# The lead-in of a decoder layer: square-root table, turned rows, gate product and the order of the first chunk's products

## The chip, the core and the metric

The kernel runs on one core of one Trainium2 chip. The metric is the device time of one execution in microseconds (us). A core has engines that run beside each other and wait for one another through semaphores: TensorE (PE in the profile, its weight loads PEld) multiplies into the PSUM banks, VectorE (DVE) and ScalarE (ACT) work element by element, GpSimd (POOL) does next to nothing here, and SyncE (SP) issues the transfers between device memory and the on-chip buffers.

## What is computed

One decoder layer in float32 for 256 prompt tokens and 32 sample tokens (8 sequences of 4), 288 in all, with a model width of 1024. Only its beginning is touched here:

```python
xn = rmsnorm(hp, norm1[i])                       # x * rsqrt(mean(x*x) + eps) * weight
mq, mk, mv, mo, mi, mf, aq, ak, av, ga, gb = split_proj(xn, w_in[i])   # one product, 10760 columns
...
ig = mi + b_igate                                # 4 columns: input gates of 4 heads
lf = log_sigmoid(mf + b_fgate)                   # 4 columns: forget gates
```

The results feed a matrix-memory branch (mLSTM) and a windowed attention branch. After them come an output projection, a mixture of 32 experts, an embedding gate and a last norm. The branches, the experts and everything behind the projection are the same before and after.

## The kernel before

The tokens lie in three tiles, t = 0 and 1 with 128 prompt rows each and t = 2 with the 32 sample rows (`ROWS`). The order of work on each engine is the order in which the code for that engine is written; nothing reorders it.

**Lead-in.** SP issues the loads of `h` (three tiles, line 362), of the constants `ca` (line 363), of the norm weights, the gate weights `wif` and the gate biases (lines 364 to 366), and then the first four chunks of `w_in` into `wraw` (line 371). ACT waits until all three tiles of `h` are there, and for each tile squares the rows with a running sum (line 469) and takes a root (line 471). DVE divides the sum (line 500), takes the reciprocal (502) and scales the rows into `xn` (503), for the three tiles in a row. TensorE turns `xn` by eight 128-column pieces per tile into PSUM (line 407; the matrix `ident` that this needs lies in `ca`). All three tiles go through the same two banks, `psG[:, 0]` and `psG[:, 1]`, so that tile t waits for DVE to have emptied what tile t-1 left there. DVE multiplies by the norm weights on the way out, two halves per tile, into `xT` (line 509).

**Gates.** TensorE multiplies the gate weights with all 288 columns of `xT`, eight products over the eight k-tiles into one bank (line 413): 36 weight columns, of which 4 and 4 are gates. DVE adds the biases (line 552) and works on the rows between the chunks of the projection: `forget_rows` (557 to 559), exponential and logarithm on ACT (479, 481), and a scan spread over the next 17 chunks.

**Projection.** 15 blocks of columns, cut into 42 chunks of 128x2048 weights (`CHUNKS`). Each prompt product is made of three: with x = xhi + xlo and w = whi + wlo, it is xhi*whi + xhi*wlo + xlo*whi. For chunk 0 ACT makes `whi` (line 473) and then `xhi` (476), DVE makes `xlo` (517) and `wlo` (355); for later chunks DVE makes both `whi` (354) and `wlo` (355) in `prepare(n)`, one chunk ahead of TensorE, in two buffers. Per chunk TensorE issues 24 products of 128x512 (line 429) and then eight products of the 32 sample rows in four column groups of the array, 32 columns each (line 433, `psT2`). SP loads chunk n once chunk n-4 has been multiplied, and issues a piece of the cache copies after every second chunk.

Of the kernel before, what the change touches and what calls it, by code (L numbers as in the profile page):

```python
# [34 lines left out]
P = 128  # L35
# [103 lines left out]
def lay_out(x):  # L139
# [11 lines left out]
    a["w_gates"] = np.concatenate([wg[:, :, 0:MH], np.zeros((P, KT, 32 - MH), np.float32), wg[:, :, MH:2 * MH]], 2)  # L151
# [46 lines left out]
def layer(nc, x_prompt, x_sample, cache_k0, cache_v0, cache_k1, cache_v1, cache_k2, cache_v2, w_in, w_pa, w_pb,  # L198
# [110 lines left out]
    wif = zaw[:, :, :].rearrange("p a b -> p (a b)")[:, 0:KT * GC].rearrange("p (k c) -> p k c", k=KT)  # L309
    bif = sb(st, "bif", [GC, 1])  # L310
    xn = zaflat[:, 0:3 * D].rearrange("p (t n) -> p t n", t=3)
    sq = zaflat[:, 3 * D:4 * D]
    ss = sb(st, "ss", [P, 3])
# [4 lines left out]
    psG = pb(st, "psG", [P, 2, 512])  # L318

# [5 lines left out]
    s_whi0 = sem(st, "s_whi_first")  # L325
# [31 lines left out]
    with nc.Block() as block:  # L357

        @block.sync
        def _(sp):  # L360
            for t, src in enumerate((x_prompt[0, 0:P], x_prompt[0, P:SEQ], x_sample.rearrange("b t d -> (b t) d"))):
                sp.dma_start(h[0:ROWS[t], t, :], src).then_inc(s_hload, 16)
# [35 lines left out]
        def _(pe):  # L398
            pe.wait_ge(s_c, 16)
            for t in range(3):  # L400
                pe.wait_ge(s_xn, t + 1)
                for half in range(2):
                    if t >= 1:
                        pe.wait_ge(s_xT, 2 * (t - 1) + half + 1)
                    for q in range(4):
                        k = 4 * half + q
                        last = pe.transpose(psG[:, half, q * P:q * P + ROWS[t]], xn[0:ROWS[t], t, k * P:(k + 1) * P],
                                            ident[0:ROWS[t], 0:ROWS[t]])
# [8 lines left out]
            for n, (i, z0, w, k0, nk) in enumerate(CHUNKS):  # L417
                pe.wait_ge(s_lo, n + 1)
# [44 lines left out]
        def _(act):  # L463
            for t in range(3):
                act.wait_ge(s_hload, 48)
# [7 lines left out]
            act.activation(whi[:, 0, :], wraw[:, 0, :], ACT.Copy).then_inc(s_whi0, 1)  # L473
# [3 lines left out]

            act.wait_ge(s_row, 1)
            act.activation(tmp, tmp, ACT.Exp).then_inc(s_rowa, 1)
            act.wait_ge(s_rowa, 1)  # L480
# [14 lines left out]
        def _(dve):  # L495
            link = Chain(dve)
            for t in range(3):
# [6 lines left out]
            dve.wait_ge(s_small, 48)  # L504
            for t in range(3):
                R = ROWS[t]
                for half in range(2):
                    dve.wait_ge(s_tr, 2 * t + half + 1)
                    dve.tensor_tensor(xT[:, 4 * half:4 * half + 4, t * P:t * P + R],
                                      psG[:, half, :].rearrange("p (q n) -> p q n", q=4)[:, :, 0:R],  # L510
# [3 lines left out]
            dve.wait_ge(s_xs, 2)  # L514
# [4 lines left out]
            def prepare(n):  # L519
# [6 lines left out]
                else:  # L526
                    dve.wait_ge(s_whi0, 1)
# [20 lines left out]
            for n in range(AHEAD):  # L548
                prepare(n)
            dve.wait_ge(s_gp, 1)  # L550
            for c in range(2):
# [1730 lines left out]
```

## Time and profile before

| what | value |
|---|---|
| median of 3 runs | 1573.91 us (1573.23 to 1575.18) |
| the profiled execution's own time | 1573.83 us |
| its span in the trace | 1572.0 us |
| TensorE busy / DVE / ACT | 1467.6 / 644.1 / 218.5 us |
| the lead-in, to the first product of chunk 0 | 22.48 us |
| the first product of chunk 1 | 29.14 us |

A timeline row gives the start in the span, the duration of the row (from the start of its first instruction to the end of its last), engine, line, operation, what it writes and reads, shape and count, and in brackets how long the engine had been idle before it and what released it. A row's name is that of the tile's storage: `za` stands for `xn` and for the dump of the squares, `zaw` for the gate weights, `ca` for the constants. A float32 product appears as two records; a `whi`, `wlo`, `xhi`, `xlo` product as one. Records of products overlap in the trace, since a product's record reaches past the start of the next; what counts is the distance from start to start.

### The profile page before, as it was taken

To read this page: it belongs to the slowest core of one execution; us is meant where nothing else is said; L and a number is where in the kernel's file an instruction comes from. 1 tells how busy PE (TensorE), PEld (TensorE's weight loads), DVE (VectorE), ACT (ScalarE), POOL (GpSimd) and SP (SyncE) were. 2 spreads that over 40 slices of the span, in tenths; PEclk is the share of its full clock that TensorE was granted. 3 is DMA by queue.
4 is the path that set the end of the run, shared out by engine and by line. 5 is a ranking of instruction groups with operands and counts; after the bars stand their busy time and mean duration, and the time that the engine had idled before them with its cause. 6 is when DMAs were issued, how large, how long until landed. Compare 5 with 4: busy or idle time off the path is not lost. (4 is left out here: it accounts for less than half of the span.)

```text
span 1572.0 us, 20163 instructions
## 1 busy us (share of the span) xinstructions
PE 1467.6 (93%) x8083; PEld 699.2 (44%) x8083; DVE 644.1 (41%) x1041; ACT 218.5 (14%) x395; POOL 0.3 (0%) x5
## 2 busy tenths in 40 slices
PE   6999999968879999999999999999999999999977
PEld 4777777655544443333333333333333333333333
DVE  5555565353356231433333323324333333333343
ACT  3101110231210020111111101101111111011022
POOL 0000000000000000000000000000000000000000
PEclk9999999988989999999999999999999999999988
DMA  5888888698999958999999999999999999999950
GB/s 196 307 314 318 319 319 315 258 358 350 417 390 392 415 226 339 397 429 429 429 427 429 429 429 427 429 428 429 428 429 429 428 429 429 428 428 428 429 207 31
DMA packets 70624, 584.30 MB, mean 372 GB/s; under 512 B 6124, under 2 KB 8656, under 8 KB 42800
## 3 DMA queue, kind: packets, MB, share of 16 engines
q1 hardware_dynamic: 65192, 574.13, 89.4%
q10 hardware_dynamic: 5384, 9.48, 1.7%
q8 instruction: 37, 0.61, 0.1%
q14 instruction: 11, 0.09, 0.0%
HBM read 569.91 MB, written 67.80 MB: 406 GB/s over the span
## 5 line engine op out<-in xcount | busy, mean ns | idle before, releaser
L1898 PE MATMUL eG<-ring,hBT 128*64 128x512 f32 x1008 | 262.6, 599 | 2.6 <-DMA ring<-w 2.6
L1898 PE MATMUL eL<-ring,hBT 128*64 128x512 f32 x1008 | 259.0, 592 | 0.0
L1940 PE MATMUL eY<-ring,hBT 128*64 128x512 f32 x1024 | 233.9, 598 | 22.0 <-ACT hBT L1980 22.0
L2049 DVE SCALAR_TENSOR_TENSOR h<-eS,rgg,h 128x512 f32<-128x512 f32 (+1 forms) x192 | 135.0, 743 | 208.8 <-PE eS L1924 205.0
L2022 DVE TENSOR_SCALAR xT<-eG 128x512 f32<-128x512 f32 x32 | 22.1, 692 | 302.0 <-PE eL L1898 302.0
L1898 PEld LDWEIGHTS eL<-ring,hBT 128*64 128x64 f32 x1008 | 72.4, 137 | 143.9 <-issue 143.9
L429 PE MATMUL psT<-whi,xhi 128*128 128x512 f32 x336 | 136.0, 405 | 0.0
L1940 PEld LDWEIGHTS eY<-ring,hBT 128*64 128x64 f32 x1024 | 67.9, 136 | 144.5 <-issue 114.9
L429 PE MATMUL psT<-wlo,xhi 128*128 128x512 f32 x336 | 131.7, 392 | 0.0
L429 PE MATMUL psT<-whi,xlo 128*128 128x512 f32 x336 | 130.8, 389 | 0.0
L1898 PEld LDWEIGHTS eG<-ring,hBT 128*64 128x64 f32 x1008 | 66.0, 136 | 130.1 <-issue 119.5
L355 DVE TENSOR_TENSOR wlo<-wraw,whi 128x2048 fp32r<-128x2048 f32 x42 | 96.3, 2292 | 1.4
L354 DVE CAST whi<-wraw 128x2048 fp32r<-128x2048 f32 x41 | 50.3, 1228 | 108.3 <-PE psT L433 108.1
L1874 PE MATMUL eA<-zg,selU 128*64 128x512 f32 x396 | 90.6, 592 | 1.6 <-DVE selU L2011 1.6
L1989 ACT ACTIVATE xT<-xT 128x512 f32<-128x512 f32 x32 | 20.2, 631 | 468.2 <-DVE xT L2022 468.2
L1924 PE MATMUL eS<-yS,selT 128*128 128x512 f32 x192 | 71.6, 454 | 3.6 <-DVE yS L2035 2.7
L429 PEld LDWEIGHTS psT<-whi,xhi 128*128 128x128 f32 x336 | 63.0, 187 | 26.0 <-issue 13.5
L429 PEld LDWEIGHTS psT<-whi,xlo 128*128 128x128 f32 x336 | 63.1, 188 | 13.9
L429 PEld LDWEIGHTS psT<-wlo,xhi 128*128 128x128 f32 x336 | 63.1, 188 | 11.7
L1924 PEld LDWEIGHTS eS<-yS,selT 128*128 128x128 f32 x192 | 29.1, 190 | 81.2 <-issue 75.5
L1976 ACT ACTIVATE selT<-eB 128x384 fp32r<-128x384 f32 x32 | 15.7, 491 | 281.6 <-PE eS L1924 281.6
L1874 PEld LDWEIGHTS eA<-zg,selU 128*64 128x64 f32 x396 | 28.4, 137 | 58.0 <-issue 56.0
(424 smaller groups left out, 1289.6 us busy)
## 6 DMA issues: line engine op xcount, KB each, us to landing
ring<-w SPq DMA_DIRECT2D x190, 2048.0 KB, 19.2
wraw<-w_in SPq DMA_DIRECT2D x42, 1024.0 KB, 6.8
k_s<-cache_k SPq DMA_DIRECT2D x8, 2040.0 KB, 10.4
v_s<-cache_v SPq DMA_DIRECT2D x8, 2040.0 KB, 31.8
ring<-CT ACTq DMA_DIRECT2D x8, 1024.0 KB, 14.2
C_s<-ring SPq DMA_DIRECT2D x8, 1024.0 KB, 13.4
k_s<-cache_k SPq DMA_DIRECT2D x4, 2032.0 KB, 9.8
v_s<-cache_v SPq DMA_DIRECT2D x4, 2032.0 KB, 9.7
```

The source lines that it names most:

```text
L354: return (lambda: dve.tensor_copy(high, raw), lambda: dve.tensor_tensor(low, raw, high.bitcast(F32), ALU.subtract))
L355: lambda: dve.tensor_tensor(low, raw, high.bitcast(F32), ALU.subtract))
L429: last = pe.matmul(ps[:, c, :], a[:, k0 + k, t * P:(t + 1) * P], b[:, k, c * 512:(c + 1) * 512], start=(k0 + k == 0 and a is xh and b is w ...
L1874: last = pe.matmul(pA[64 * c:64 * c + 64, :], selU[:, t, 0:CAP], x2[:, t, c * 512:(c + 1) * 512], start=(t == 0), stop=(t == 2))
L1898: last = pe.matmul(ps[64 * hh:64 * hh + 64, :], xgT[:, k % 4, (k // 4) * CAP:(k // 4 + 1) * CAP], src[:, c, col:col + 512], start=False, s ...
L1924: pe.matmul(pSc[c][:, :], selT[:, t * P:(t + 1) * P], yS[:, c, :], start=True, stop=True).then_inc(S["sc"], 1)
L1940: last = pe.matmul(pY[64 * hh:64 * hh + 64, :], acT[:, k % 4, (k // 4) * CAP:(k // 4 + 1) * CAP], ring[:, c, col:col + 512], start=False, ...
L1976: act.activation(selT, pB[:, 0:3 * P], ACT.Copy).then_inc(S["selT"], 1)
L1989: act.activation(sg, glu, ACT.Sigmoid, scale=ALPHA).then_inc(S["sg"], 1)
L2022: dve.tensor_scalar(glu, pG[:, :], LIMIT, None, ALU.min).then_inc(S["glu"], 1)
L2049: dve.scalar_tensor_tensor(out=x, in0=pSc[c][0:R, :], scalar=rgg[0:R, t:t + 1], in1=x, op0=ALU.mult, op1=ALU.add).then_inc(S["acc"], 1)
```

## The change

- ACT: a root of one column (of `vaug`, ones) is taken at the very start, so that the table with the root is loaded first. The first tile of `h` has a semaphore of its own (`s_h0`).
- DVE: the order is norm of tiles 0 and 1, output of tile 0, norm of tile 2, outputs of tiles 1 and 2. Each tile is turned into two banks of its own (`psN`: `psG`, `psT1`, `psT0`), and TensorE no longer waits for the output of the tile before.
- Gates: the weights are laid out with 32 columns per k-tile instead of 36, and k-tile k goes to column group k mod 4, so that four partial sums of two k-tiles each lie on four times 32 partitions of one bank. ACT copies them to `gparts`, and two small products with the 0/1 matrix `expert` add them up into `psG[:, 1]`.
- Chunk 0: first the eight sample products, then eight products xhi*whi, then the two gate sums, then eight xlo*whi, then eight xhi*wlo. DVE prepares chunk 1 before it turns to the gate rows; from chunk 2 on all stands as before.

```diff
+            act.wait_ge(s_aug, 1)
+            act.activation(rs[:, 2:3], vaug[:, 0, 0, MD:MD + 1], ACT.Sqrt)
             for t in range(3):
-                act.wait_ge(s_hload, 48)
+                act.wait_ge(s_hload if t else s_h0, 32 if t else 16)
...
             act.wait_ge(s_w[0], 16)
-            act.activation(whi[:, 0, :], wraw[:, 0, :], ACT.Copy).then_inc(s_whi0, 1)
+            act.activation(whi[:, 0, :], wraw[:, 0, :], ACT.Copy).then_inc(s_xs, 1)
...
+            act.wait_ge(s_gp, 1)
+            act.wait_ge(s_ss, 3)
+            act.activation(gparts, psG[:, 0, 0:TOK], ACT.Copy).then_inc(s_rowa, 1)
```

```diff
                 for half in range(2):
-                    if t >= 1:
-                        pe.wait_ge(s_xT, 2 * (t - 1) + half + 1)
...
-                        last = pe.transpose(psG[:, half, ...
+                        last = pe.transpose(psN[t][:, half, ...
...
             for k in range(KT):
-                last = pe.matmul(psG[0:GC, 0, 0:TOK], wif[:, k, :], xT[:, k, :], start=(k == 0), stop=(k == KT - 1))
+                g = k % 4
+                last = pe.matmul(psG[32 * g:32 * g + 32, 0, 0:TOK], wif[:, k, :], xT[:, k, :],
+                                 start=(k < 4), stop=(k >= 4), skip_group_check=True)
             last.then_inc(s_gp, 1)
-            pe.wait_ge(s_xs, 4)
+            pe.wait_ge(s_w[0], 16)
+            for k in range(nk):
+                for g in range(4):
+                    pe.matmul(psT2[32 * g:32 * g + 32, 0:w // 4], xT[:, k, SEQ:TOK], ...
+            pe.wait_ge(s_xs, 3)
+            first_products(xhi, whi, True)
+            pe.wait_ge(s_rowa, 1)
+            for c in range(2):
+                last = pe.matmul(psG[32 * c:32 * c + MH, 1, 0:TOK], CAc("expert")[:, c * MH:(c + 1) * MH], gparts,
+                                 start=True, stop=True, skip_group_check=True)
+            last.then_inc(s_gp, 1)
+            pe.wait_ge(s_xs, 5)
+            first_products(xlo, whi, False)
+            pe.wait_ge(s_lo, 1)
+            first_products(xhi, wlo, False).then_inc(s_free, 1)
```

```diff
-            for t in range(3):
+            def normed(t):
...
+            normed(0)
+            normed(1)
+            dve.wait_ge(s_small, 48)
+            turned(0)
+            normed(2)
+            turned(1)
+            turned(2)
...
-            for n in range(AHEAD):
+            for n in range(AHEAD + 1):
                 prepare(n)
-            dve.wait_ge(s_gp, 1)
+            dve.wait_ge(s_gp, 2)
```

On TensorE, from the start of the program to the end of chunk 0, before (`psG<-ca,za` is the turning of the rows, `psG<-xT,zaw` the gate product; the three kinds of row at line 429 repeat for 21 more rows, and then come the sample rows, line 433):

```order
L407 MATMUL psG<-ca,za 128x128 x16
L407 MATMUL psG<-ca,za 128x32 x8
L413 MATMUL psG<-xT,zaw 36x288 x8
L429 MATMUL psT<-whi,xhi 128x512
L429 MATMUL psT<-wlo,xhi 128x512
L429 MATMUL psT<-whi,xlo 128x512
```

The same stretch of TensorE in the changed kernel, where `psT<-wraw,xT` is the sample rows and `psG<-za,ca` is the sum of the gate parts:

```order
L407 MATMUL psG<-ca,za 128x128 x8
L407 MATMUL psT<-ca,za 128x128 x8
L407 MATMUL psT<-ca,za 128x32 x8
L414 MATMUL psG<-xT,zaw 32x288 x8
L432 MATMUL psT<-wraw,xT 32x256 x8
L424 MATMUL psT<-whi,xhi 128x512 x8
L439 MATMUL psG<-za,ca 4x288 x2
L424 MATMUL psT<-whi,xlo 128x512 x8
L424 MATMUL psT<-wlo,xhi 128x512 x8
```

The sample rows have moved ahead of chunk 0's other products, and those that need `xlo` and `wlo` to the end. On DVE, from the first norm to the splits of chunk 1, before (`ss` and `rs` the norm, `za<-h,rs` the scaled rows, `xT` the outputs of the turned rows, `grow` the gate rows):

```order
L500 TENSOR_SCALAR ss<-ss 32x1
L502 RECIPROCAL rs<-ss 32x1
L503 TENSOR_SCALAR za<-h,rs 32x1024
L509 TENSOR_TENSOR xT<-psG,cols 128x4x128 x4
L509 TENSOR_TENSOR xT<-psG,cols 128x4x32 x2
L517 TENSOR_TENSOR xlo<-xT,xhi 128x8x128 x2
L355 TENSOR_TENSOR wlo<-wraw,whi 128x2048
L552 TENSOR_SCALAR grow<-psG,bif 4x288 x2
L354 CAST whi<-wraw 128x2048
L355 TENSOR_TENSOR wlo<-wraw,whi 128x2048
```

The same stretch of DVE in the changed kernel:

```order
L547 TENSOR_TENSOR xT<-psG,cols 128x4x128 x2
L538 TENSOR_SCALAR ss<-ss 32x1
L540 RECIPROCAL rs<-ss 32x1
L541 TENSOR_SCALAR za<-h,rs 32x1024
L547 TENSOR_TENSOR xT<-psT,cols 128x4x128 x2
L547 TENSOR_TENSOR xT<-psT,cols 128x4x32 x2
L563 TENSOR_TENSOR xlo<-xT,xhi 128x8x128 x2
L357 TENSOR_TENSOR wlo<-wraw,whi 128x2048
L356 CAST whi<-wraw 128x2048
L357 TENSOR_TENSOR wlo<-wraw,whi 128x2048
L597 TENSOR_SCALAR grow<-psG,bif 4x288 x2
```

The norm of the sample rows now stands behind the output of tile 0, and the gate rows behind both splits of chunk 1.

## Rows read from the trace of the kernel before

**Rows 1.** Windows: stretch, length, busy time of each engine (instructions), PEclk, DMA.
```profile
60.00:300.00 240.00, 240.00 (x1726) 180.82 (x1725) 136.03 (x120) 24.40 (x41) 0.00 (x0) 1.00 0.84 309
...
480.00:1500.00 1020.00, 989.25 (x4600) 364.17 (x4598) 365.87 (x631) 119.64 (x215) 0.00 (x0) 1.00 0.98 414
```

**Rows 2.** Waits of the DMA queue, 0 to 300 us: total, times, longest.
```profile
SPq L371 <- PE psT L433: 243.6, 38, 22.9
```

**Rows 3.** Timeline of the lead-in up to the gate product, all engines.
```profile
0.73 1.28 ACT L469 ACT_TABLE_LOAD   x1 [0.73 <-PEq L2274]
...
6.10 1.06 ACT L469 ACTIVATE za<-h 128x1024 f32<-128x1024 f32 x1 [4.08 <-DMA h<-x_sample]
...
7.26 1.28 ACT L471 ACT_TABLE_LOAD   x1
...
8.56 0.20 ACT L471 ACTIVATE ss<-ss 128x1 f32<-128x1 f32 x1
8.67 1.04 ACT L469 ACTIVATE za<-h 128x1024 f32<-128x1024 f32 x1
...
9.83 0.15 DVE L500 TENSOR_SCALAR ss<-ss 128x1 f32<-128x1 f32 x1
...
9.90 1.94 PE L407 MATMUL psG<-ca,za 128*128 128x128 f32 x8 [9.90 <-DVE za L503]
...
10.46 0.75 DVE L503 TENSOR_SCALAR za<-h,rs 128x1024 f32<-128x1024 f32 x1
...
11.58 1.89 ACT L473 ACTIVATE whi<-wraw 128x2048 fp32r<-128x2048 f32 x1
...
12.56 1.27 DVE L509 TENSOR_TENSOR xT<-psG,cols 128x512 f32<-128x512 f32 x2
...
13.38 2.57 PE L407 MATMUL psG<-ca,za 128*128 128x128 f32 x12 [1.54 <-DVE xT L509]
13.86 1.06 ACT L476 ACTIVATE xhi<-xT 128x1024 fp32r<-128x1024 f32 x1 [0.39 <-DVE xT L509]
...
16.77 0.29 DVE L509 TENSOR_TENSOR xT<-psG,cols 128x128 f32<-128x128 f32 x1 [0.49 <-PE psG L407]
```

**Rows 4.** Landings after issue: tile 0 (issued 0.73), `ca` (2.12), chunk 0 (4.04).
```profile
DMA to landing us min/median/max: 3.3/3.3/3.3
...
DMA to landing us min/median/max: 5.3/5.3/5.3
...
DMA to landing us min/median/max: 6.4/6.4/6.4
```

**Rows 5.** Timeline from the gate product to chunk 1, all engines.
```profile
17.11 5.43 PE L413 MATMUL psG<-xT,zaw 128*36 128x288 f32 x16 [0.38 <-DVE xT L509]
...
17.17 2.36 DVE L517 TENSOR_TENSOR xlo<-xT,xhi 128x1024 fp32r<-128x1024 f32 x2
...
19.45 2.28 DVE L355 TENSOR_TENSOR wlo<-wraw,whi 128x2048 fp32r<-128x2048 f32 x1
19.52 0.18 PEld L413 LDWEIGHTS psG<-xT,zaw 128*36 128x36 f32 x1 [0.30 <-issue]
19.96 2.05 PEld L413 LDWEIGHTS psG<-xT,zaw 128*36 128x36 f32 x9 [0.25 <-issue]
22.48 0.19 PEld L429 LDWEIGHTS psT<-whi,xhi 128*128 128x128 f32 x1 [0.46 <-issue]
22.59 1.03 DVE L552 TENSOR_SCALAR grow<-psG,bif 4x288 f32<-4x288 f32 x2 [0.86 <-PE psG L413]
...
23.63 1.23 DVE L354 CAST whi<-wraw 128x2048 fp32r<-128x2048 f32 x1
...
28.14 1.07 PE L433 MATMUL psT<-wraw,xT 128*32 128x256 f32 x16
...
29.14 0.50 PE L429 MATMUL psT<-whi,xhi 128*128 128x512 f32 x1
```

**Rows 6.** Timeline of TensorE, 462 to 469 us.
```profile
465.70 3.78 PE L1432 MATMUL pX<-za,xT 128*128 128x512 f32 x4 [4.75 <-DMA za<-w_pa]
```

More of the change, by code:

```diff
@@ L312, in layer @@
     sq = zaflat[:, 3 * D:4 * D]
+    gparts = sq[:, 0:TOK]
     ss = sb(st, "ss", [P, 3])
@@ L412, in _, with first_products @@
             for k in range(KT):
-                last = pe.matmul(psG[0:GC, 0, 0:TOK], wif[:, k, :], xT[:, k, :], start=(k == 0), stop=(k == KT - 1))
+                g = k % 4
+                last = pe.matmul(psG[32 * g:32 * g + 32, 0, 0:TOK], wif[:, k, :], xT[:, k, :],
+                                 start=(k < 4), stop=(k >= 4), skip_group_check=True)
             last.then_inc(s_gp, 1)
-            pe.wait_ge(s_xs, 4)
+            def first_products(a, b, first):
+                nk = CHUNKS[0][4]
+                wide = lambda x: x[:, 0, :].rearrange("p (k n) -> p k n", k=nk)
+                for t, ps in enumerate((psT0, psT1)):
+                    for c in range(MW // 512):
+                        for k in range(nk):
+                            last = pe.matmul(ps[:, c, :], a[:, k, t * P:(t + 1) * P], wide(b)[:, k, c * 512:(c + 1) * 512],
+                                             start=first and k == 0, stop=False)
+                return last
+            _, _, w, _, nk = CHUNKS[0]
+            pe.wait_ge(s_w[0], 16)
+            for k in range(nk):
+                for g in range(4):
+                    pe.matmul(psT2[32 * g:32 * g + 32, 0:w // 4], xT[:, k, SEQ:TOK],
+                              wraw[:, 0, :].rearrange("p (k n) -> p k n", k=nk)[:, k, g * w // 4:(g + 1) * w // 4],
+                              start=(k == 0), stop=False)
+            pe.wait_ge(s_xs, 3)
[9 more added lines that the diff above has]
+            first_products(xhi, wlo, False).then_inc(s_free, 1)
             for n, (i, z0, w, k0, nk) in enumerate(CHUNKS):
+                if n == 0:
+                    continue
                 pe.wait_ge(s_lo, n + 1)
@@ L503, in _, with turned @@
                 dve.tensor_scalar(xn[0:R, t, :], h[0:R, t, :], rs[0:R, t:t + 1], None, ALU.mult).then_inc(s_xn, 1)
-            dve.wait_ge(s_small, 48)
-            for t in range(3):
+            def turned(t):
                 R = ROWS[t]
@@ L547, in _ @@
             AHEAD = NW - 1
-            for n in range(AHEAD):
+            for n in range(AHEAD + 1):
                 prepare(n)
-            dve.wait_ge(s_gp, 1)
-            for c in range(2):
-                dve.tensor_scalar(grow[:, c, :], psG[32 * c:32 * c + MH, 0, 0:TOK], bif[32 * c:32 * c + MH, :], None, ALU.add)
+            dve.wait_ge(s_gp, 2)
+            link.many(*[dve.tensor_scalar(grow[:, c, :], psG[32 * c:32 * c + MH, 1, 0:TOK], bif[32 * c:32 * c + MH, :], None, ALU.add)
+                        for c in range(2)])
             dve.wait_ge(s_c, 16)
```

25 lines of the change are left out of this document (13 added, 12 removed).

## The prediction

> **What bounds the kernel now.** I read the windows first. From 60 to 300 us TensorE is busy 240.00 of 240.00 us [rows 1]: the projection is a stream of products without a gap, and from 480 to 1500 us it is busy 989 of 1020 us with the DMA engines at 0.98. The change touches neither stretch. It touches what stands ahead of the stream, so the question is when the stream starts and whether a start that is earlier is passed on to the end. The waits of the DMA queue answer the second part: SP waited 38 times, 243.6 us in all, for the sample products of a chunk [rows 2], so the transfers behind the fourth chunk are paced by TensorE and not by the clock on the wall. I take it that whatever chunk 1 gains is passed on whole.
>
> The mark that I follow is therefore the first product of chunk 1, at 29.14 us [rows 5]; from there on both kernels do the same. Up to it the timeline shows a chain of single steps: TensorE idles until 9.90, turns rows with a gap until tile 2, multiplies the gates from 17.11 to 22.48 and then needs 6.66 us for chunk 0 (24 products from 22.48 to 28.14, sample rows from 28.14 to 29.14) [rows 3, 5].
>
> **The start of the gate product.** Before, it is 17.11. I walk the changed order with the durations of the trace.
>
> The first tile's chain is no longer on the path. Its rows are there at 0.73 + 3.3 = 4.0 us [rows 4], the table load (0.73 to 2.01) now is the one with the root, and the load at 7.26 is gone. From the start of a square to the start of the scaled rows it takes 10.46 - 8.67 = 1.79 us without a load between, and the scaling 0.75 [rows 3]: tile 0 is ready at 6.6. But the matrix for turning lies in `ca`, issued at 2.12 and landing 5.3 us later [rows 4]: TensorE turns tile 0 from 7.4, eight pieces in 1.94 us [rows 3], halves ready at about 8.5 and 9.4.
>
> The second tile waits for both remaining loads. The square at 6.10 was released by the sample rows [rows 3], so tile 1's square starts at 6.10 as tile 0's did before, and its rows are scaled at 6.10 + 1.79 + 0.75 = 8.64. Here the removed table load pays: before, one tile's rows were ready at 9.75, now two tiles' are at 8.64.
>
> From there DVE carries the chain. Its next step is the output of tile 0, which also needs the norm weights, the gate weights and the biases. Their landing stands in no row; they were issued between `ca` and chunk 0, which landed at 7.4 and 10.44 [rows 4], and are 164 KB (128 x 328 floats) ahead of chunk 0's 1024, so a seventh of that distance: 7.8, before the 8.64. At the far end, 10.44, this would cost 1.7. Output of tile 0: a half takes 1.27 / 2 = 0.64 [rows 3]; the first runs from 8.7 to 9.3, the second from 9.4 to 10.05. Norm of tile 2: from the division to the start of the scaling 10.46 - 9.83 = 0.63 [rows 3], ACT's root in it, then 0.75: 11.5. ACT's square of that tile was done long before, and TensorE has turned tile 1 by 11.3 without waiting for DVE, since the banks are separate. Output of tile 1: 1.27, to 12.8; tile 2 is turned meanwhile (12 pieces took 2.57 [rows 3], eight narrow ones less than two thirds of that). Output of tile 2: twice 0.29 [rows 3], to 13.4. The gate product started 0.05 behind it before, so now at **13.5, 3.6 us earlier**.
>
> **Gate product and sample rows.** Before, sixteen records from 17.11 to 22.48. Weight loads up to 19.52 stand 0.48 apart, and the nine from 19.96 on take 2.05 us, 0.24 apart [rows 5]: the spacing halves, so TensorE ran at 1.2 GHz for its first 2.85 us of products and at 2.4 GHz from 19.96 (the PEclk column says 1.00 for all of it; the spacing decides). What it did before it rose: turning rows with short gaps, then 2.85 us of gate products. Now the eight products go to four column groups. The nearest row is line 433: sixteen records of 256 columns in four groups took 1.07 us, 1.00 to the next product [rows 5], which is four rounds side by side and not sixteen in a row. Four rounds of the gate product are then 4 x 0.48 = 1.92 us at the low level (0.97 at the high one), 13.5 to 15.4. If the clock rises 2.85 us after the first gate product as before, that is 16.35. The sample rows cost 1.00 at the high level; from 15.4 to 16.35 half the rate does 0.47 of it, the rest ends at 16.9.
>
> **Chunk 0.** 24 products in 5.66 us are 1.89 per eight [rows 5]. xhi*whi: 16.9 to 18.8. It needs ACT's three copies: the low root of tile 2 ends at 10.5, the chunk has landed at 4.04 + 6.4 = 10.44 [rows 4], `whi` takes 1.89 and each `xhi` 1.06 [rows 3], the second not before tile 1's output at 12.8: done at 14.5, no wait. The copy of the gate parts (288 columns, so less than the 1.06 of 1024) follows at 15.7 and is over before 16.8, under the sample rows and the first eight products; if that cover were gone it would cost its full length, at most 1.06. Gate sums: two products of 288 columns, no row of that shape. Side by side they are two rounds of 0.24, one after the other four, 0.49 to 0.97; a change between full and narrow products costs about 0.1 (28.14 to 29.14 is 1.00 for four rounds of 0.21 to 0.24, line 433). I take 0.7, nearer to side by side, as line 433 shows that: to 19.5. xlo*whi to 21.4, xhi*wlo to **23.25**.
>
> DVE must keep up: `xlo` from 14.5, 2.36, to 16.9; `wlo` 2.28, to 19.15; `whi` of chunk 1 1.23 and its `wlo` 2.28, to 22.7 [rows 5]. Each is ready when TensorE asks (19.5, 21.4, 23.25), the last with 0.55 to spare. The gate rows' biases (1.03 [rows 5]) now come behind that; ACT's exponential waits for them, and no product does until the scan ends, many chunks later. DVE then has 29.9 - 22.7 = 7.2 us until chunk 2 for these and one more pair of splits (3.5), so chunk 2 isn't late either.
>
> **Sum.** Chunk 1 starts at 23.25 in place of 29.14: **5.9 us earlier**. By parts: 3.6 from the start of the gate product, 3.4 from the gate product (5.37 to 1.92), less 0.47 for sample rows at the low level, less 0.7 for the sums. The profiled execution took 1573.83, 0.08 under the median, so 1573.9 - 5.9 = 1568.0.
>
> **A rule weighed.** In the row, the load at 7.26 takes 1.28 and the root starts at 8.56, 0.02 behind its end [rows 3]. The Trainium skill (ScalarE: Activation LUTs, What ACT_TABLE_LOAD costs) adds a drain of about 1.38 us, 2.66 for a switch. The trace doesn't agree: there is no room for a drain. By the page's price the removed load would be worth 1.4 us more, an estimate, and the forecast 1566.6; I go by the row.
>
> **Rivals.**
> 1. *The clock rises later.* What precedes the gate product now is denser turning and then shorter products. If the low level holds for 5.7 us instead of 2.85 (twice the row), half of the difference is lost: 1.4 us, 1569.4. For it: one execution shows one moment only. Against: the products follow each other as closely as before.
> 2. *The clock is up already at the gate product*, because the rows are now turned from 7.4 to 11.3 almost without a gap. Then 1.4 less on TensorE, but DVE holds chunk 1 until 22.7: 6.4 earlier, 1567.5. Against: before, eight turns ran from 9.90 and twelve from 13.38 in 2.57 us, and the gate product still started at the low level [rows 3, 5]. The Trainium skill (TensorE: Matmul & The Clock Gate, Part 4: PE-mode transpose) says that turning rows doesn't count towards the higher clock; the trace agrees as far as it goes.
> 3. *The column groups of the gate product don't run side by side.* Sixteen records as before, 5.4 us: 3.6 of the sum is left less 0.7 for the sums, about 2.9, 1571.0. Line 433 speaks against it.
> 4. *The gain is absorbed later.* The first transfer that TensorE waits for long is `w_pa`, 4.75 us ahead of 465.70 [rows 6]. Were it bound to a fixed time, nothing would be left: 1573.9. Against: it stands on SP's queue behind the projection's own transfers, which TensorE paces.
> 5. *Slower: the low clock holds through the whole first chunk.* The work from 13.5 on (0.97 + 1.00 + 5.66 + 0.6) is 8.2 us at the high level and 16.4 at the low: 29.9, past 29.14. With another 2.85 us of low clock in chunk 1, half of it lost: 2.2 us slower, 1576.1. It decides once the low level lasts for more than about 14.6 us from the first gate product. Against: 2.85 in the trace.
>
> **How the numbers follow.** Forecast 0.57 (1567 to 1569; the three runs shown spread by 2 us, and my chain has a dozen steps good to 0.05 each), rival 1 0.20, rival 2 0.09, rival 3 0.05, rival 4 0.06, rival 5 0.03. Predicted is the likeliest, 1568.0. The range holds the forecast and rivals 1 and 2, widened by the spread of the runs, to just under rival 3's time: 1566.2 to 1570.8; what is left out is rivals 3 to 5 and the edges. A measurement of this kernel tells about 0.2%, 3.1 us, from no change: faster is below 1570.8, which the forecast and rivals 1 and 2 give nearly whole and rival 3 in less than half, 0.88; rivals 3 (the rest) and 4 give 0.09; slower 0.03.
>
> **What would show it.** In the changed profile: one table load before the first square, the square of tile 0 at about 4.0 and of tile 1 at 6.1; first turned row at 7.4; gate product at 13.5, its sixteen records in about 2 us; first xhi*whi product near 17; chunk 1 at 23.2, and no idle time of TensorE between chunk 0 and chunk 2. The projection should end 5.9 us earlier, and the stages behind it keep their lengths. The forecast is wrong if the gate product starts later than 14.5 (then a wait in DVE's chain was overlooked), if DVE and not TensorE releases chunk 1, or if the gap between the two traces shrinks after 300 us.

## The result and the profile after

| | before | after |
|---|---|---|
| median, first comparison | 1574.35 us (1573.23 to 1575.23, 6 runs) | 1565.22 us (1564.4 to 1569.59, 6 runs) |
| ratio after / before | | 0.9946 [0.9935, 0.9956] |
| all runs of the study | 1574.64 us (124 runs) | 1567.63 us (12 runs) |
| profiled execution, its span | 1573.83, 1572.0 us | 1565.12, 1563.3 us |

The change made the kernel faster, by more than forecast: 1565.22 is 2.8 us under the 1568.0 predicted and 1.0 under the range. Six more runs of the same code, in a later comparison, had a median of 1567.78. The comparisons ran on several chips, and the medians of the kernel before lie between 1574.14 and 1575.08 in them; each ratio below is to the runs of before on the same chip.

The timeline of the changed kernel's lead-in, all engines (start, duration, engine, line, operation, in brackets the idle time before it and its releaser; line 497 is the new root, 503 the squares, 547 the outputs of the turned rows, 439 the gate sums, 461 the later chunks), the counterpart of [rows 3, 5]:

```profile
0.73 1.28 ACT L497 ACT_TABLE_LOAD   x1 [0.73 <-PEq L2320]
...
2.03 0.20 ACT L497 ACTIVATE rs<-vaug 128x1 f32<-128x1 f32 x1
...
4.12 1.06 ACT L503 ACTIVATE za<-h 128x1024 f32<-128x1024 f32 x1 [1.89 <-DMA h<-x_prompt]
...
6.48 1.06 ACT L503 ACTIVATE za<-h 128x1024 f32<-128x1024 f32 x1 [0.78 <-DMA h<-x_sample]
...
7.56 1.97 PE L407 MATMUL psG<-ca,za 128*128 128x128 f32 x8 [7.56 <-DMA ca<-ca_in]
...
11.43 1.67 DVE L547 TENSOR_TENSOR xT<-psT,cols 128x512 f32<-128x512 f32 x4
...
13.15 2.15 PE L414 MATMUL psG<-xT,zaw 128*32 128x288 f32 x16 [0.53 <-DVE xT L547]
...
15.07 1.60 PE L432 MATMUL psT<-wraw,xT 128*32 128x256 f32 x16
...
16.61 2.11 PE L424 MATMUL psT<-whi,xhi 128*128 128x512 f32 x8
...
18.64 0.66 PE L439 MATMUL psG<-za,ca 128*4 128x288 f32 x4
...
19.23 2.11 PE L424 MATMUL psT<-whi,xlo 128*128 128x512 f32 x8
...
20.17 2.29 DVE L357 TENSOR_TENSOR wlo<-wraw,whi 128x2048 fp32r<-128x2048 f32 x1
...
21.18 1.98 PE L424 MATMUL psT<-wlo,xhi 128*128 128x512 f32 x8
...
22.99 0.39 PE L461 MATMUL psT<-whi,xhi 128*128 128x512 f32 x1
```

One table load instead of two, the gate product at 13.15 (before 17.11), done in 1.92 to the next product (before 5.37), and chunk 1 at 22.99: 6.15 us earlier. `wlo` of chunk 1 is ready at 22.46, so TensorE and not DVE sets that start. Behind it the windows (busy time of PE, PEld, DVE, ACT, POOL, then PEclk and DMA) and the wait for `w_pa` stand as in [rows 1, 6], the latter 8.9 us earlier than its 465.70 (windows, then timeline). The 1.01 us without work in the first window lie at its end, where the projection is already over (attention starts at 298.02):

```profile
60.00:300.00 240.00, 238.99 (x1726) 179.78 (x1724) 133.12 (x118) 27.34 (x44) 0.00 (x0) 1.00 0.83 303
480.00:1500.00 1020.00, 989.49 (x4598) 364.06 (x4596) 363.10 (x625) 120.82 (x217) 0.00 (x0) 1.00 0.98 415
```

```profile
456.81 2.07 PE L1478 MATMUL pX<-za,xT 128*128 128x512 f32 x2 [4.68 <-DMA za<-w_pa]
```

So most of the gain is there before the projection, but the two profiles differ behind it too. By the first products of each stage:

```text
                               before    after   difference
start to attention stage       304.35   298.02     6.33
attention stage to w_pa        161.35   158.79     2.56
w_pa to last eS product       1051.95  1050.37     1.58
last eS to first fT              4.60     7.42    -2.82
first fT to end                 49.77    48.73     1.04
```

`eS` is the last product of the experts, `fT` the first of the last block. The 6.33 is the 6.15 and 0.18 from chunk 1 itself: it now follows full products and not the narrow ones of the sample rows, and takes 6.53 us to chunk 2 where it took 6.71. The other rows are stages that the change doesn't touch. The experiments ask whether their differences belong to the change.

### The profile page after: what moved, and what is told of

It is laid out like the page before. It is cut to its first block and busy times, and to the rows that moved or that the text cites. A ratio compares the mean times of both kernels' runs of the same rounds, so it can differ in the third digit from the quotient of the medians.

```text
span 1563.3 us, 20170 instructions
## 1 busy us (share of the span) xinstructions
PE 1458.2 (93%) x8087; PEld 693.9 (44%) x8087; DVE 643.7 (41%) x1041; ACT 217.8 (14%) x396; POOL 0.3 (0%) x5
## 5 line engine op out<-in xcount | busy, mean ns | idle before, releaser
L461 PE MATMUL psT<-whi,xhi 128*128 128x512 f32 x328 | 132.6, 404 | 0.0
```

What stands on the lines that cost most here:

```text
L461: last = pe.matmul(ps[:, c, :], a[:, k0 + k, t * P:(t + 1) * P], b[:, k, c * 512:(c + 1) * 512], start=(k0 + k == 0 and a is xh and b is w ...
```

## Experiments

**The parts, one undone at a time.** `ag` multiplies the gates in one column group as before (and so has no parts to sum), `ao` takes chunk 0 in the old order, `at` has no early root and no early first tile, `ap` turns all rows through two banks with the old order on DVE. The core of each:

```diff
-                last = pe.matmul(psG[32 * g:32 * g + 32, 0, 0:TOK], wif[:, k, :], ...   # ag
+                last = pe.matmul(psG[0:GC, 0, 0:TOK], wif[:, k, :], xT[:, k, :], ...
-            first_products(xhi, whi, True)                                              # ao: and the other two
-            act.activation(rs[:, 2:3], vaug[:, 0, 0, MD:MD + 1], ACT.Sqrt)              # at
+                act.wait_ge(s_hload, 32)
-    psN = (psG, psT1, psT0)                                                             # ap
+    psN = (psG, psG, psG)
```

> The changed kernel with the gate product as before: 36 weight columns, one column group, no sums of parts. By the steps of the prediction the gate product takes 5.2 to 5.4 us instead of 1.9, the sums (0.7) fall away, and a part of the sample rows no longer runs at the low clock: chunk 1 starts at 25.1 instead of 22.99, 2.1 later. Time 2.1 above the changed kernel, 1567.3, if the rest stays as it is, give or take 3 by the place theory.

> The changed kernel with chunk 0 in the old order: gate sums, then after both xlo and wlo are there the three products interleaved, then the sample rows. TensorE then waits for wlo, which ends at 19.0: chunk 0 starts there and chunk 1 at 25.7, 2.7 later than in the changed kernel. Time 1567.9 if the rest stays as it is, give or take 3 by the place theory.

> The changed kernel without its first part: no early root, and all three tiles of the input awaited by the first square, as before. By the steps of the prediction the second tile's rows are ready at 11.2 instead of 9.0, and everything on DVE's chain comes 2.2 later: gate product at 15.3, chunk 1 at 25.2; time 2.2 above the changed kernel, 1567.4.

> The changed kernel with the turned rows as before: all tiles through the same two banks, TensorE waiting for each output, DVE norming all three tiles first. From the first output to the gate product it was 4.55 us before; here the outputs can start at 10.5: gate product at 15.05 instead of 13.15, chunk 1 at 24.9; time 1.9 above the changed kernel, 1567.1.

| | median us (runs) | ratio to before | gate product | chunk 1 |
|---|---|---|---|---|
| `ag` | 1570.36 (9) | 0.9969 [0.9959, 0.9979] | 13.91 | 27.33 |
| `ao` | 1571.27 (9) | 0.9969 [0.9957, 0.9981] | 13.81 | 29.13 |
| `at` | 1572.46 (11) | 0.9982 [0.9972, 0.9991] | 17.27 | 26.48 |
| `ap` | 1566.96 (5) | 0.9947 [0.9934, 0.996] | 15.79 | 26.83 |

Every part delays chunk 1 when it is taken out, by more than was expected (25.1, 25.7, 25.2 and 24.9), and all but `ap` also come out 3.1 to 5.1 us above the time expected. In `ag` the sixteen records of the gate product took 6.80 us to the next product, since the low level held for 5.69 us from their start. In `at` the removed root also put the first table load behind the wait for the rows, so that it undid more than meant: two rows of its timeline show the load where the square used to start.

```profile
6.63 1.28 ACT L502 ACT_TABLE_LOAD   x1 [6.63 <-DMA h<-x_sample]
7.92 1.06 ACT L502 ACTIVATE za<-h 128x1024 f32<-128x1024 f32 x1
```

In `ao` TensorE had done the gates early and then waited for the splits; its timeline and the windows of that stretch:

```profile
13.81 1.18 PE L414 MATMUL psG<-xT,zaw 128*32 128x288 f32 x16 [0.91 <-DVE xT L522]
15.52 1.13 PE L420 MATMUL psG<-za,ca 128*4 128x288 f32 x4 [0.53 <-ACT za L489]
19.68 0.77 PE L436 MATMUL psT<-whi,xhi 128*128 128x512 f32 x1 [3.04 <-DVE wlo L357]
20.25 0.63 PE L436 MATMUL psT<-wlo,xhi 128*128 128x512 f32 x1
20.68 0.63 PE L436 MATMUL psT<-whi,xlo 128*128 128x512 f32 x1
```

```profile
15.50:25.50 10.00, 6.94 (x18) 4.68 (x19) 9.44 (x10) 1.62 (x2) 0.00 (x0) 0.50 0.22 87
25.70:29.00 3.30, 3.30 (x27) 2.11 (x25) 0.00 (x0) 1.62 (x2) 0.00 (x0) 1.00 0.00 0
```

PEclk is 0.50 (1.2 GHz) from 15.5 to 25.5 and 1.00 (2.4 GHz) behind it. The 3.04 us without work for TensorE lie inside this stretch; they did not bring the clock down, since the gate sums ahead of them already take 1.13 us, where they took 0.66 in the changed kernel. About 14 of chunk 0's 24 products stand 0.43 apart instead of 0.23, which makes some 2.8 us besides the wait. Whether the wait also kept the clock down for longer this one profile can't show.

**A delay at the end of the lead-in.** `b3`, `b8`, `b15` are the kernel before with 3, 8 and 15 products 128x512 ahead of chunk 0 whose results nothing uses (0.226 us each at the high level: 0.7, 1.8, 3.4 us), `a4` and `a12` the changed kernel with 4 and 12 (0.9, 2.7) ahead of the gate sums. They ask whether later stages absorb a shift.

```diff
+            for _ in range(4):
+                pe.matmul(psG[:, 1, :], xhi[:, 0, 0:P], whi[:, 0, 0:512], start=True, stop=True, skip_group_check=True)
```

> The kernel before with 3 more products ahead of chunk 0: a delay of 0.7 us and nothing else. Place theory: the length of the stage behind the projection changes from 168.1, if to the 164.7 of the changed kernel then the kernel with more work is the faster one, 1571.7. Cause theory: length stays 168.1, time 1575.0. Lottery theory: 1575.0 with the same spread as before.

> The kernel before with 8 more products ahead of chunk 0: a delay of 1.8 us. Place theory: a length of its own, anything from 164 to 169, time 1572 to 1577. Cause theory: length stays 168.1, time 1576.2. Lottery theory: 1576.2 with the same spread as before.

> The changed kernel with 4 more products of 128x512 (0.23 us each, their result unused) between the first eight products of chunk 0 and the gate sums: a pure delay of 0.9 us of the projection and of all behind it. Open is where 3.2 us beyond the forecast came from: chunk 1 starts 6.15 us earlier than before, near the forecast 5.9, but the stretch from the end of the projection to the output products (start of the first turned head to about the third output product) takes 164.7 us instead of 168.1, with 3 stretches of low clock in place of 6. Place theory (the low stretches come at moments that don't move with the program, so the length depends on where the stage starts): that length changes with the delay, time 1566 give or take 3. Cause theory (the change itself shortens the stage): length stays 164.7, time 1566.1. Lottery theory (each execution draws its low stretches anew, whatever the kernel): times of one kernel spread over 5 us, median within 2 of 1568.

> The same with 12 more products: a delay of 2.7 us. Place theory: the stage then starts 3.6 us ahead of that of the kernel before and its length may become the long one of before, 168.1; time up to 1571.3. Cause theory: length stays 164.7, time 1567.9. Lottery theory: spread over 5 us, median within 2 of 1570.

> The kernel before with 15 useless products ahead of chunk 0, a delay of 3.4 us. Delays of 0.8 and 1.9 us had left the time 1 us lower. Place theory: the cost of the low clock in the attention stage goes up again at some delay; if here, the stage from attention to the first output product is 161 again and the time 1578. If any product ahead of chunk 0 helps for another reason (a clock that is up earlier, say): stage 158.6 to 159.3, time 1575.5.

| | delay | median us (runs) | ratio to before |
|---|---|---|---|
| `b3` | 0.7 | 1573.25 (12) | 0.999 [0.9982, 0.9999] |
| `b8` | 1.8 | 1573.61 (12) | 0.9996 [0.9987, 1.0004] |
| `b15` | 3.4 | 1575.59 (11) | 1.0002 [0.9993, 1.0011] |
| `a4` | 0.9 | 1563.97 (6) | 0.9929 [0.9917, 0.9941] |
| `a12` | 2.7 | 1566.75 (6) | 0.995 [0.9936, 0.9963] |

All five come out 2.1 to 4.6 us lower than their delay added to all runs of the kernel that they start from. It is not absorption at some place, since it doesn't grow with the delay: from `b3` to `b15` the time rises by 2.3 for 2.7 more delay, from `a4` to `a12` by 2.8 for 1.8. Nor does the place in time decide, as the place theory of the expectations has it: the stretch from the attention stage to `w_pa` took 158.6 to 159.3 us in all five. A delay is passed on; each of these additions also brings a gain of its own.

**The attention stage filled.** `bk` (before) and `ak` (changed) carry 57 products 128x128 without use between the heads, to keep TensorE busy where its clock was low at times.

```diff
+                    pe.matmul(psO[:, half, 2 * P:3 * P], ident, ident, start=True, stop=True, skip_group_check=True)
```

> The kernel before with useless 128x128 products on TensorE in the attention stage: one after each of the 12 turned heads, ten ahead of the first and five ahead of each other wait for the softmax, into free columns of the bank that TensorE writes next; results unused. They only fill TensorE's waits. Clock theory (low clock in the stages behind the projection costs the time that varies from run to run and from kernel to kernel): no low stretch, or hardly one, between the start of the attention stage and its last product, that part 52 us instead of 56.1, median 3 us below that of before, 1571.7. If the low clock is not on the path there: 56 us or more, median 1574.7 to 1576.

> The changed kernel with the same filling of the attention stage. Clock theory: that part 52 us instead of 54.0, median about 2 us below the changed kernel, 1563.5, and the distance to the filled kernel before shrinks from 9 towards the 6.3 of the lead-in. If something else than the clock made the changed kernel faster by 3 us more than its lead-in, the distance stays 9.

`bk` took 1571.86 us (12 runs), 0.998 [0.997, 0.9989]; `ak` 1564.84 (6 runs), 0.9939 [0.9924, 0.9954]. From the start of the attention stage to its last `psO` product both took 50.48 us in place of 56.09 and 54.03, but the next stretch, from the first `mTR` product to `w_pa`, took 105.73 and 105.16 in place of 102.63 and 102.29. TensorE still waits for `w_pa` at its end (4.71 and 4.64 us; without the filling 4.75 and 4.68): the transfer sets the end of the two, and what attention gains is waited away there. So `bk` comes close to the 1571.7 that the clock theory expected, but not by its cause. What remains, 2.8 us in both, is again about the gain that the delays brought.

**Both kernels again.** `a0` is the changed kernel, `b0` the kernel before, each for a second profile.

> The changed kernel once more, for a second profile and more runs. Both theories: chunk 1 at 23.0 to 24.5 (the clock may rise later than in the first profile), median 1565 to 1566.5. Place theory: the stage from the start of attention to the first output product is near 159 again (158.8 in the first profile, 161.35 before). Lottery theory: anything from 158 to 162.

> The kernel before, once more, for a second profile of it. In the first the stretch from the start of the attention stage to the first product with w_pa (pX) took 161.35 us, the longest of the 14 profiles so far; the 13 others, of kernels changed only in the lead-in or in the attention stage, lie from 158.11 to 160.03. If the length belongs to the kernel (to where its work stands against the clock, or to where its program lies in memory), it is 161.35 within 0.5 again. If it was a draw of that one execution, it is 158.6 to 160. The time is that of the kernel before either way, 1574 to 1575.

`a0`: 1567.78 us (6 runs), 0.9952 [0.9939, 0.9966]. `b0`: 1574.71 (11 runs), 1.0001 [0.9992, 1.0011]. In `b0` the stretch from attention to `w_pa` took 157.53 instead of 161.35, with the same code. So the 2.56 in the table above was a draw, that is, what one execution happened to give. The 1.58 is in doubt likewise: from `w_pa` to the last `eS` product the 20 profiles of this study, with the same code there, lie between 1050.19 and 1054.68 us, and the 1050.37 of the changed kernel's first profile is the second shortest (`a0` 1052.19). A stage's length in one profile is good to some 2 to 4 us only. The projection alone doesn't vary: from chunk 1 to the attention stage all 20 profiles took 275.03 to 275.20 us, so that whatever chunk 1 gains or loses arrives there whole.

The starts of the lead-in's steps are draws too. For each profile with an unchanged lead-in (`al1` and `ak14` are described below; `bc3`, `bc8` and `ac3`, also from there, have tiny products added in waits of TensorE), the start of the gate product, how long from there the granted clock stood at 1.2 GHz and the start of chunk 1:

```text
lead-in of before                      lead-in of after
          gate   low   chunk 1                   gate   low   chunk 1
before   17.11   2.80   29.14          after    13.15   3.06   22.99
b0       17.76   3.06   29.96          a0       13.54   0      22.74
bk       18.35   4.34   31.14          ak       13.68   0      22.98
bc3      18.16   5.14   31.35          al1      13.54   0*     23.47
bc8      17.99   5.52   31.37          ac3      14.31   5.42   25.27
                                       ak14     13.67   5.85   24.79
mean     17.87          30.59          mean     13.65          23.71
* then low from 14.73 on, for part of the sample rows and of the first eight products
```

On the mean chunk 1 starts 6.9 us earlier (6.7 without `bc3`, `bc8` and `ac3`); with the 0.18 that is 7.1, and the medians of all runs lie 1574.64 - 1567.63 = 7.0 apart. The profile of before that the forecast started from had the earliest start of its five.

**Where the gain of an added product comes from.** In the timeline of TensorE at the last block the changed kernel starts `fT` late, and the kernel before, here in its second profile, stops after two records for which it waits for nothing (`issue`); with one or three products more far ahead, neither (rows of `after`, `b0`, `bc3`, `al1`, in this order, one fence for each; the last fence, of `ak`, has the stop later in the block):

```profile
1506.52 1.46 PE L1970 MATMUL eS<-yS,selT 128*128 128x512 f32 x2 [0.19 <-DVE h L2095]
...
1514.61 2.95 PE L2185 MATMUL fT<-ca,h 32*128 32x32 f32 x16 [6.63 <-PEq L2121]
```

```profile
1514.37 0.80 PE L1924 MATMUL eS<-yS,selT 128*128 128x512 f32 x1 [0.16 <-DVE h L2049]
1518.98 0.39 PE L2139 MATMUL fT<-ca,h 32*128 32x32 f32 x2 [3.81 <-PEq L2075]
1522.23 2.77 PE L2139 MATMUL fT<-ca,h 32*128 32x32 f32 x14 [2.85 <-issue]
```

```profile
1521.75 2.96 PE L2141 MATMUL fT<-ca,h 32*128 32x32 f32 x16 [3.99 <-PEq L2077]
```

```profile
1513.90 2.96 PE L2187 MATMUL fT<-ca,h 32*128 32x32 f32 x16 [3.97 <-PEq L2123]
```

```profile
1513.72 2.31 PE L2193 MATMUL fT<-ca,h 32*128 32x32 f32 x13 [4.22 <-PEq L2129]
1516.83 0.80 PE L2193 MATMUL fT<-ca,h 128*128 128x128 f32 x3 [0.80 <-issue]
```

Between `eS` and `fT` TensorE's sequencer jumps over a second pass of the experts that isn't needed (3.3 to 3.9 us, in every kernel). Counting TensorE's records behind the jump gives the place of the stop. First the runs that were made to tell code from delay: 3 and 8 tiny products (128x32, no use of the result) ahead of the turning in the kernel before, 3 between the turning of tiles 1 and 2 in the changed one, all in waits of TensorE; then one product in the wait for `w_pa`, some 430 us behind the lead-in, and `ak` with 14 there.

```diff
+                for _ in range(3 if t == 2 else 0):                                                       # ac3
+                    pe.matmul(psT0[:, 0, 0:32], ident, ident[:, 0:32], start=True, stop=True, skip_group_check=True)
+            for _ in range(1):                                                                            # al1
+                pe.matmul(pX[0][:, 0, 0:32], ident, ident[:, 0:32], start=True, stop=True, skip_group_check=True)
             xs_products(pe, hAT, KT, wa_, [(s_wa, 64, 0)], 0, pX, pX2, s_pa, s_pe_, beside)
```

> The kernel before with 3 tiny products (128x32, results not used) at the very start of TensorE's program, while TensorE waits for the first rows: they move all of TensorE's later code by three products and delay nothing, so the gate product still begins at 17.1 to 17.5 and chunk 1 at 29.1 to 30.1. Theory code position (three or more products anywhere ahead move the program and so change the later stages): the stretch from the start of the attention stage to pX 158.6 to 159.3 instead of 161.35, the time about 1572.3, some 2 below the kernel before. Theory of delay or of draws: the time that of the kernel before within 0.7.

> As the run with 3 tiny products, with 8 of them, still inside the wait for the first rows. Code position: another position, so the later stages may again differ from the kernel before, by 1 to 2.5 us below it as with the 8 large products (which delayed by 1.8 and yet cost -1.1 in the mean). Delay or draws: the time that of the kernel before within 0.7.

> The changed kernel with 3 tiny products (128x32, results not used) between the turning of tiles 1 and 2, inside a wait of TensorE: chunk 1 still at 22.7 to 23.0. In the three profiles with exactly the changed kernel's TensorE program after the gate product (the changed kernel twice, and it without the early root) the stretch from the last eS to the first fT at the start of the last block took 7.4 to 8.2 us, TensorE coming 2.9 to 3.2 us later than SP and ScalarE there; in all the others 4.6 to 5.2. Theory code position: 4.6 to 5.2 here, and a time 2.5 to 3 below the two runs of the changed kernel together (1567.6), so about 1564.7. Theory that it hangs on the moment at which the block starts, or draws: 7.4 to 8.2 again, or a time of 1565 to 1567.8.

> The changed kernel with one tiny product (128x32, result not used) in TensorE's wait for w_pa, 450 us behind the lead-in: the lead-in and all stages up to there keep their code, the last block's code moves by two instructions. In the profiles so far TensorE stands still once behind its jump over the skipped pass, in the middle of instructions that wait for nothing, and the place goes with the number of TensorE instructions ahead of the jump: 16457 executed: behind 9 instructions of the last block (the run with the gate product in one group); 16460: behind 6 (the kernel before, both profiles); 16465: behind 1 (the changed kernel twice, and without the early root); 16466 and 16467: nowhere in the first 40. Theory code position: with 16467 no stop, last eS to first fT 4.6 to 5.2 instead of 7.4 to 8.1, and a time 2.5 to 3 below the two runs of the changed kernel together (1567.6), about 1564.7. Rival (the lead-in's own code or its timing does it): 7.4 to 8.1 again, 1567 to 1568.

> The changed kernel with its attention stage filled by products without use, and 14 tiny products (128x32, results not used) more in the wait for w_pa: 256 instructions of TensorE more ahead of the last block than the changed kernel has. With 228 more (the filled kernel without the 14) the stop behind the jump came behind 29 instructions and took 1.2 us, which is where it would lie if code came in pieces of 256 instructions (16465 + 1 + 256 = 16693 + 29). Theory code position in pieces of 256: the stop is back behind 1 instruction, as in the changed kernel, last eS to first fT 7.4 to 8.1 (4.9 without the 14), the time 1 to 2.5 above the filled kernel without them (1564.8). Rival (no period, or the 29 was chance): 4.6 to 5.2, the time 1564.8 within 1.

| | median us (runs) | ratio to before |
|---|---|---|
| `bc3` | 1572.46 (11) | 0.9982 [0.9971, 0.9993] |
| `bc8` | 1571.75 (11) | 0.9983 [0.9971, 0.9994] |
| `ac3` | 1565.35 (5) | 0.9942 [0.9923, 0.9962] |
| `al1` | 1564.62 (6) | 0.9943 [0.993, 0.9956] |
| `ak14` | 1565.40 (5) | 0.9937 [0.9925, 0.995] |

```text
            TensorE records    the stop behind     its      last eS to
            ahead of the jump  the jump: after     length   first fT
ag               16457         9 instructions      2.45       4.98
before, b0       16460         6                   2.65 3.14  4.60 4.61
after, a0, at    16465         1                   3.09 to 3.52   7.42 to 8.16
b3, ao           16466         none                           4.71 4.84
ap, al1          16467, 16469  none                           4.65 4.77
bc3 to bc8, seven kernels
                 16471..16491  none                           4.59 to 5.15
bk               16688         none seen                      5.14
ak               16693         29                  1.22       5.02
ak14             16749         none                           4.62
```

The count leaves out three records of the sequencer's own just ahead of the jump. The first two columns add up to 16466 wherever there is a stop, and for `ak` to 16722, which is 256 more. (By that sum `bk` would stop after 34, which it reaches 2.9 us behind the jump. By the next figures a stop of 0.1 to 0.7 us would be left there, and none is seen.) So the stop lies at fixed places of TensorE's code, two of which are 256 instructions apart. In all seven stops the first instruction behind the place came 3.0 to 3.6 us after the first one behind the jump, whether TensorE had by then done 1 instruction or 29. I read this as code that comes in pieces: the piece with the jump's target is there when the jump ends, the next some 3 us later. Where the target lies one to nine instructions ahead of a boundary, nearly all of that time is lost; with 29 it is 1.2; with no boundary near, nothing. `al1` is the decisive run: lead-in and all stages up to `w_pa` keep their code, the last block's moves, and the stop is gone. The Trainium skill (Runtime: NRT & Kernel Launch, Instruction fetch mechanics) has code refilled in blocks of 256 instructions, in order ahead of the sequencer, and a taken branch out of reach that forces a fetch. The rows agree with it, and add its price here; that there is no boundary at half or a quarter of the 256 no run shows, since none has its target close enough ahead of one.

`ak14` missed its aim. It was meant to be 256 instructions behind the changed kernel, but a tiny product is four records, not two, so it is 284 behind and past the boundary; without a stop it fits the rule, but the stop was not brought back on purpose.

By time, moving the code saves 2.5 us in the kernel before (1574.64 to 1572.12, the 22 runs of `bc3` and `bc8`, each clear of the kernel before by its interval), about the stop's length. In the changed kernel the medians lie 2.7 apart (1567.63 to 1564.95, the 22 runs of `ac3`, `al1`, `ak`, `ak14`), but the runs overlap (1564.40 to 1571.04 and 1563.20 to 1569.76): there the profiles show the stop gone, and the times only agree with it. With the stop told apart, the parts undone cost 2.7 (`ag`) and 4.8 us (`at`) against 1567.63, since they have the stop, and 6.3 (`ao`) and 2.0 (`ap`) against 1564.95, since they have none; by chunk 1 they should cost 3.6, 2.8, 5.4 and 3.1 (against the mean of 23.71). The differences, up to 2.1 in `at`, stay open. Of the group with delays it accounts for the kernel before: less the delay, `b3`, `b8`, `b15` lie at 1572.5, 1571.8 and 1572.2. `a4` and `a12`, at 1563.1 and 1564.0, lie 1.9 and 0.9 under 1564.95, which the stop doesn't explain. Last, it says that the first table's -2.82 is not the change's: before loses about as much some instructions later, inside its row "first fT to end".

## Why the prediction was right in its chain and too small in its sum

**The lead-in held.** Forecast and measured: first square 4.0 and 4.12, second 6.1 and 6.48, first turned row 7.4 and 7.56, gate product 13.5 and 13.15, its rounds 1.92 and 1.92, end of the sample rows 16.9 and 16.61, gate sums 0.7 and 0.59, chunk 1 23.25 and 22.99, DVE ready for it 22.7 and 22.46. The largest misses are 0.38 at the second square, whose rows came later, and 0.35 at the gate product: the output of the turned rows of tiles 1 and 2, taken as 1.27 + 0.58 and measured as 1.67, makes half of it, and the rounding up of the walk's steps most of the rest. That the whole chain fits is in part luck, for in one point this execution is not the usual one. The forecast let the clock rise 2.85 us after the first gate product, and here it rose after 3.06. Of the eight profiles whose code is that of the changed kernel up to the gate product or has only idle products added (`after`, `a0`, `ak`, `al1`, `ac3`, `ak14`, `a4`, `a12`) it is the only one near that: in three the clock was up before the product, in four it rose 5.4 to 5.9 us after its start.

**The step that failed is "in place of 29.14".** I took chunk 1's start in the one profile as that of the median run, because its total lay 0.08 under the median. Its total was typical by two errors against each other: the lead-in was the earliest of five (their mean is 30.59, 1.45 later) and the stretch from attention to `w_pa`, 161.35, the longest of all profiles (3.8 above `b0`, 1.3 above the next). Against the mean the same chain gives 30.59 - 23.25 = 7.3 and with the 0.18 of chunk 1 7.5, where all runs show 7.0. So of the 3.2 us by which the measured gain (1574.35 - 1565.22 = 9.1) exceeds the forecast 5.9, this step makes about 1.1 (7.0 against 5.9). The other 2.1 are the distance of the first comparison from all runs together.

**"Passed on whole" held, "keep their lengths" did not.** Delays of 2.7 and 1.8 us more came out as 2.3 and 2.8, and `w_pa` moved along, so rival 4 falls. But the stages behind the projection vary by up to 4.5 us from run to run, which one pair of profiles can't tell from an effect. The first six runs of the changed kernel lay 2.6 under the next six, and the two sets overlap (1564.40 to 1569.59 and 1565.03 to 1571.04). Between their two profiles 1.8 us of it lie in the stretch from `w_pa` to the last `eS` product and 0.7 in the stop; no experiment says why, and it stays open. By the median of all twelve, 1567.63, the time would lie inside the range.

**Rivals 1 and 2 are draws of the same kernel.** In `ak14` the low level held for 5.85 us from the gate product and chunk 1 came 1.8 later than in the first profile, about as rival 1 has it (1.4). In `a0` and `ak` the clock was up before the gate product, and DVE held chunk 1 until 22.74 and 22.98, as rival 2 has it (22.7); the rows of `a0`:

```profile
11.95 0.69 PE L407 MATMUL psT<-ca,za 32*128 32x32 f32 x8 [0.47 <-DVE za L541]
13.54 1.18 PE L414 MATMUL psG<-xT,zaw 128*32 128x288 f32 x16 [0.91 <-DVE xT L547]
...
22.74 0.50 PE L461 MATMUL psT<-whi,xhi 128*128 128x512 f32 x1 [0.63 <-DVE wlo L357]
```

The sixteen records take 1.18 us there and 2.15 in the first profile. So what I took for rival explanations with a chance each are shares of the executions of one kernel, and a forecast of its median has to weigh them: in the eight profiles the clock rose as late as rival 1 has it four times and as early as rival 2 has it three times, to which I gave chances of 0.20 and 0.09. Rival 3 falls by the 1.92 of four rounds; `ag`, with the sixteen in a row, needs 6.80 us for them and is 2.7 us slower than the changed kernel's 1567.63. Rival 5 didn't happen in the changed kernel; in `ao`, with chunk 0 in the old order, the low level did hold for 10 us.

**The rule weighed** fell as the row had it: the early root starts at 2.03, 0.02 after its load, without a drain.

## What to carry to other kernels

A mark that is read from one profile is a draw: take the profile of before twice or more, and compare the mark's mean, before a difference of 1 or 2 us is given to a change. When a change moves time in stages that it doesn't touch, add a useless instruction in a wait: if that alone moves the time, look at the jumps of the program and count the instructions from their targets to where the engine stops for nothing. Such a stop costs one idle product to remove: with it ahead of `w_pa` (`al1`) the changed kernel has no stop in its profile and took 1564.62 us, against 1565.22 and 1567.78 in its own two comparisons.

## What the runs showed of the hardware that I had not expected

- Behind a taken jump TensorE ran one to 29 instructions and then stood still until 3.0 to 3.6 us after the first instruction behind it, in seven profiles; the place is set by the count of instructions ahead of it, and two such places lie 256 apart.
- In `a0`, `ak`, `al1` and `ao` TensorE reached the high level while it had done nothing but turn rows, between 11.3 and 12.3 us, and in `at` at 15.65 (in the rows of `a0` above the last eight turns already take 0.69 us, where the changed kernel's first profile has 1.06). The Trainium skill (TensorE: Matmul & The Clock Gate, Part 4: PE-mode transpose) says that turning doesn't count towards it; I wrote that the trace agreed as far as it goes, and these five disagree.
- A float32 product of 128x32 is four records on TensorE (two weight loads, two products): `al1` has 16469 ahead of its jump where the changed kernel has 16465.
